# Retention mask in halves with the first state copied by ScalarE, and decay-step sums as high and low part products

### What does this kernel compute?

```python
# gated delta rule
g = -jnp.exp(a_log) * jax.nn.softplus(a + dt_bias)
gcum = jnp.cumsum(_scalar_chunks(g), axis=-1)
diff = gcum[..., :, None] - gcum[..., None, :]
decay = jnp.exp(jnp.where(causal, diff, -jnp.inf))
...
# retention
inner = jnp.einsum('nbhij,nbhjv->nbhiv',
                   jnp.einsum('nbhik,nbhjk->nbhij', qc, kc) * d_mat, vc)
kv = jnp.einsum('nbhck,nbhcv->nbhkv', kc * zeta, vc)
def step(r, inp):
    inner_c, qx_c, kv_c = inp
    o = inner_c + jnp.einsum('bhck,bhkv->bhcv', qx_c, r)
    r = r * chunk_gamma[:, None, None] + kv_c
    return r, o
```

### What was edited?

The tile of ones becomes fp32r (and is read as fp32 elsewhere). The decay steps are split in a high and a low part, VectorE makes two products with the triangle instead of one, and TensorE makes two fp32r products for each bank instead of one fp32 product. In retention, VectorE applies the mask in two halves, each with its own signal, and ScalarE instead of VectorE copies the first state.

```diff
-        ONES = at("ones", [P, P], F32, G + 512)
+        ONESR = at("ones", [P, P], F32R, G + 512)
+        ONES = ONESR[:, :].bitcast(F32)
+        GUH = at("decay_steps_hi", [P, NB * H, P], F32R, AR + 40960)
+        GUL = at("decay_steps_lo", [P, NB * H, P], F32R, AR + 32768)
+        SMR = at("small_r", [P, 12, 16], F32R, G + 7264)
+        GGH = SMR[:, 5, :]
+        GGL = SMR[:, 4, :]
...
 # ScalarE, ret_out(h), after the copy of the keys
+                act.wait_ge(rk_filled, RK_FILLED0 + 2 * h + 2)
+                nc.scalar.activation(RST[:, 0, :], PS[:, 7, 0:P], ACT.Copy).then_inc(rk_copied, 1)
...
 # VectorE, ret_scores(h)
-                v.tensor_tensor(RS[:, :, :], PS[:, 5, :].rearrange("p (c i) -> p c i", c=NB),
-                                DR[:, h, 0:P].unsqueeze(1).broadcast_to([P, NB, P]), MUL).then_inc(rs_ready, 4)
+                for c in (0, 2):
+                    v.tensor_tensor(RS[:, c:c + 2, :], PS[:, 5, c * P:(c + 2) * P].rearrange("p (c i) -> p c i", c=2),
+                                    DR[:, h, 0:P].unsqueeze(1).broadcast_to([P, 2, P]), MUL).then_inc(rs_ready, 2)
                 dve.wait_ge(rk_filled, RK_FILLED0 + 2 * h + 2)
-                v.tensor_copy(RST[:, 0, :], PS[:, 7, 0:P]).then_inc(rs_ready, 1)
+                dve.wait_ge(rk_copied, RK_COPIED0 + 2 * h + 2)
...
 # VectorE, unit 12
-                    v.tensor_tensor(T[:, :, :], UPPER.unsqueeze(1).broadcast_to([P, 16, P]), lastdim(GG), MUL) \
-                        .then_inc(gu_ready, 1)
+                    step(v.tensor_copy(GGH, GG))
+                    step(v.tensor_tensor(GGL, GG, f32(GGH), SUB))
+                    v.tensor_tensor(GUH[:, :, :], UPPER.unsqueeze(1).broadcast_to([P, 16, P]), lastdim(f32(GGH)),
+                                    MUL).then_inc(gu_ready, 1)
+                    v.tensor_tensor(GUL[:, :, :], UPPER.unsqueeze(1).broadcast_to([P, 16, P]), lastdim(f32(GGL)),
+                                    MUL).then_inc(gu_ready, 1)
                     dve.wait_ge(g_copied, 1)
...
 # TensorE, ret_head(h)
                 def cross(c):
-                    pe.wait_ge(rs_ready, 7 * h + 4 + c)
+                    if c == 1:
+                        pe.wait_ge(rk_copied, RK_COPIED0 + 2 * h + 2)
+                    else:
+                        pe.wait_ge(rs_ready, 6 * h + 3 + c)
...
-                pe.wait_ge(rs_ready, 7 * h + 4)
+                pe.wait_ge(rs_ready, 6 * h + 2)
                 value(0)
                 for c in range(1, NB):
+                    if c == 2:
+                        pe.wait_ge(rs_ready, 6 * h + 4)
                     value(c)
...
 # TensorE, after unit 13
-                    pe.wait_ge(gu_ready, 1)
+                    pe.wait_ge(gu_ready, 2)
                     mm(PS[:, 4, 0:16], UPPER, GG, start=True, stop=True).then_inc(gc_filled, 1)
                     for c in (1, 2, 3, 0):
                         if c == 0:
                             pe.wait_ge(gc_ready, 1)
-                        ins = mm(PS[:, 4 + c, :], ONES[:, :],
-                                 T[:, 4 * c:4 * c + 4, :].rearrange("p h i -> p (h i)"), start=True, stop=True)
+                        mm(PS[:, 4 + c, :], ONESR[:, :],
+                           GUH[:, 4 * c:4 * c + 4, :].rearrange("p h i -> p (h i)"), start=True, stop=False)
+                        ins = mm(PS[:, 4 + c, :], ONESR[:, :],
+                                 GUL[:, 4 * c:4 * c + 4, :].rearrange("p h i -> p (h i)"), start=False, stop=True)
```

More of the change, by code:

```diff
@@ L1532, in ret_scores @@
                 dve.wait_ge(rs_filled, 4 * h + 4)
-                v.tensor_tensor(RS[:, :, :], PS[:, 5, :].rearrange("p (c i) -> p c i", c=NB),
-                                DR[:, h, 0:P].unsqueeze(1).broadcast_to([P, NB, P]), MUL).then_inc(rs_ready, 4)
+                for c in (0, 2):
+                    v.tensor_tensor(RS[:, c:c + 2, :], PS[:, 5, c * P:(c + 2) * P].rearrange("p (c i) -> p c i", c=2),
+                                    DR[:, h, 0:P].unsqueeze(1).broadcast_to([P, 2, P]), MUL).then_inc(rs_ready, 2)
                 dve.wait_ge(rk_filled, RK_FILLED0 + 2 * h + 2)
-                v.tensor_copy(RST[:, 0, :], PS[:, 7, 0:P]).then_inc(rs_ready, 1)
+                dve.wait_ge(rk_copied, RK_COPIED0 + 2 * h + 2)
                 for c in (1, 2):
-                    dve.wait_ge(rs_ready, 7 * h + 4 + c)
+                    if c == 2:
+                        dve.wait_ge(rs_ready, 6 * h + 5)
                     v.scalar_tensor_tensor(out=RST[:, c, :], in0=RST[:, c - 1, :],
@@ L2436, in ret_head @@
                 pe.wait_ge(upd_done, updated)
-                pe.wait_ge(rk_copied, RK_COPIED0 + h + 1)
+                pe.wait_ge(rk_copied, RK_COPIED0 + 2 * h + 1)
                 for j in range(3):
@@ L2610, in _ @@
                         pe.wait_ge(ro_ready, heads)
-                        pe.wait_ge(rs_ready, 7 * heads)
+                        pe.wait_ge(rs_ready, 6 * heads)
                     level(LEVEL_AT[u])
@@ L2616, in _ @@
                 if u == 24:
-                    pe.wait_ge(rs_ready, 28)
+                    pe.wait_ge(rs_ready, 24)
                     pe.wait_ge(upd_done, 16)
```

### What does the profiler show before the change?

How to read it: one execution, slowest core, us unless ns; L and a number is a source line. 1 busy time by engine, 2 the same in 40 slices (tenths; PEclk the granted TensorE clock), 3 DMA queues, 4 the chain that set the end, 5 groups by cost and what they waited for, 6 DMA issues and landing times.

```text
span 1069.5 us, 16330 instructions
## 1 busy us (share of the span) xinstructions
PE 1061.2 (99%) x5966; PEld 871.7 (82%) x5966; DVE 718.7 (67%) x1030; ACT 465.9 (44%) x813; POOL 518.8 (49%) x387
## 2 busy tenths in 40 slices
PE   9999999999999999999999999999999999999997
PEld 7788888888888888888888888877788788888886
DVE  4887988248656666666685556458654678886863
ACT  6335411647443333333334445245554644344663
POOL 5445442233544444444456666533347677532551
PEclk9999999999999999999999999999999999999999
DMA  8963630520332323232323325322124322212222
GB/s 219 168 94 66 93 72 10 158 79 16 120 102 79 118 78 118 78 111 85 108 79 108 95 83 162 86 79 79 40 79 119 94 58 67 80 40 80 79 80 78
DMA packets 101773, 97.33 MB, mean 91 GB/s; under 512 B 4944, under 2 KB 95824, under 8 KB 101328
## 3 DMA queue, kind: packets, MB, share of 16 engines
q1 hardware_dynamic: 101424, 95.97, 32.3%
q10 hardware_dynamic: 288, 0.52, 0.1%
HBM read 94.38 MB, written 2.10 MB: 90 GB/s over the span
## 4 chain that ended last, share of the span: by engine, by line
PE 97%; DVE 1%; DMA 0%; ACT 0%; issue 0%; DVEq 0%; ACTq 0%
PE ps L2172 27%; PE ps L2174 27%; PE ps L2173 27%; PE ps L2789 4%; PE ps L2723 1%; PE ps L2734 1%; PE ps L2711 1%; PE ps L2474 1%; PE ps L2247 1%; PE ps L2486 1%; PE ps L2250 1%; PE ps L2253 1%; PE ps L2421 0%; DMA x_t<-in_x 0%; PE ps L2771 0%; PE ps L2517 0%
## 5 line engine op out<-in xcount | busy, mean ns | idle before, releaser
L624 POOL TENSOR_TENSOR w_lo<-raw,w_hi 128x512 fp32r<-128x512 f32 (+2 forms) x327 | 445.0, 1374 | 509.6 <-ACT w_hi L771 466.6
L771 ACT ACTIVATE w_hi<-raw 128x512 fp32r<-128x512 f32 x278 | 171.2, 627 | 180.6 <-PE ps L2174 165.3
L2172 PE MATMUL ps<-x_a,w_hi 128*128 128x512 f32 x592 | 238.2, 402 | 0.2 <-DVE x_a L1380 0.2
L2174 PE MATMUL ps<-x_a,w_lo 128*128 128x512 f32 x592 | 230.8, 390 | 0.0
L2173 PE MATMUL ps<-x_a,w_hi 128*128 128x512 f32 x592 | 230.7, 390 | 0.0
L2172 PE MATMUL ps<-x_b,w_hi 128*128 128x512 f32 x416 | 162.2, 390 | 0.0
L2174 PE MATMUL ps<-x_b,w_lo 128*128 128x512 f32 x416 | 161.8, 389 | 0.0
L2173 PE MATMUL ps<-x_b,w_hi 128*128 128x512 f32 x416 | 161.8, 389 | 0.0
L2172 PEld LDWEIGHTS ps<-x_a,w_hi 128*128 128x128 f32 x592 | 111.2, 188 | 30.6 <-issue 5.9
L2173 PEld LDWEIGHTS ps<-x_a,w_hi 128*128 128x128 f32 x592 | 111.3, 188 | 23.8 <-issue 2.2
L2174 PEld LDWEIGHTS ps<-x_a,w_lo 128*128 128x128 f32 x592 | 111.1, 188 | 23.6
(11 more groups left out here) (407 smaller groups left out, 1673.8 us busy)
## 6 DMA issues: line engine op xcount, KB each, us to landing
raw<-in_w_up SPq DMA_DIRECT2D x44, 512.0 KB, 4.0
raw<-in_w_in SPq DMA_DIRECT2D x28, 512.0 KB, 7.8
raw<-in_c_w_in SPq DMA_DIRECT2D x24, 512.0 KB, 4.6
raw<-in_a_w_in SPq DMA_DIRECT2D x18, 512.0 KB, 4.2
raw<-in_w_down SPq DMA_DIRECT2D x16, 512.0 KB, 4.4
raw<-in_w_out SPq DMA_DIRECT2D x8, 512.0 KB, 4.0
raw<-in_c_w_out SPq DMA_DIRECT2D x8, 512.0 KB, 4.2
raw<-in_w_down SPq DMA_DIRECT2D x8, 384.0 KB, 3.4
```

The costliest lines, as they stand in the source:

```text
L624: nc.gpsimd.tensor_tensor(ring_half(WL, n), raw_half(n), f32(ring_half(WH, n)), SUB) \
L771: nc.scalar.activation(ring_half(WH, n), raw_half(n), ACT.Copy).then_inc(w_hi, 1)
L2172: mm(out, w_hi_, x_hi_, start=first, stop=False)
L2174: return mm(out, w_lo_, x_hi_, start=False, stop=last)
```

### How long did it take before?

| | us |
|---|---|
| time, median of 3 runs | 1071.06 (1070.56 to 1071.3) |
| the profiled execution's own time | 1071.28 |
| its span | 1069.5 |
| PE busy | 1061.2 (99%) |
| DVE busy | 718.7 (67%) |
| ACT busy | 465.9 (44%) |
| POOL busy | 518.8 (49%) |
| granted clock of TensorE, mean | 0.998 |
| share of PE in the chain that ended last | 97% |
| two fp32r products of a projection, start to start (97.19 and 97.42 us) | 0.23 |
| splits of weights on GpSimd (L624): one at 89.82 us | 2.90 |
| the same, four from 99.23 us | 6.99 together |
| TensorE begins the last weights of unit 15 | 105.24 |

### Did it help?

The edit hardly moved the run time (+0.15%).

The changed kernel takes 1072.29 us (median of 20 runs, 1071.47 to 1073.94); the kernel before, run 20 times as well, 1070.88 us (1069.97 to 1071.37). The ratio is 1.0015 with a 95% interval of 1.0009 to 1.0021: 1.4 us slower, a small difference and clear of the scatter.

The account below looks back on a forecast made before the run. TensorE, busy 99% of the span, was taken to bound the kernel where the change acts. Decay sums at about +0.2 us and retention gaining 0.3 us sum to -0.1 us: 1070.9 us, range 1069.8 to 1071.9.

Parts of the forecast that it names:

- Two fp32r products cost 1.8 us where the fp32 products cost 3.43: Decay-step sums on TensorE: eight fp32r products take 1.8 us against 3.43 us for four fp32 products; 1.6 us looks free.
- The copy moves by 1.9 us, and the last bank ends 0.2 us later: Decay-step sums: VectorE's copy moves from 93.79 to about 95.7 us, the last bank's end from 96.2 to 96.45; about +0.2 us.
- GpSimd's later splits take 1.75 us each, with over 1 us of room: Weight splits behind L651, which moves back about 2 us: at 1.75 us each they leave TensorE over 1 us of room.
- the way to slower that was named and set aside: Four GpSimd weight splits at 2.9 us each, the second ending near 107 us, wanted near 106; 1072.8 us; slower, chance 0.04.
- Retention gives 0.08 us a head, 0.3 us in all: Four retention heads: first cross product starts near 150.1 us against 150.19; about 0.08 us a head, 0.3 us in all.

Follow-up runs that it names:

- run 20: Not a label but a count: the unchanged kernel before was launched 20 times, median 1070.88 us (1069.97 to 1071.37).

### Why was the prediction wrong?

The prediction was 1070.9 us (1069.8 to 1071.9) and no change, with a forecast sum of -0.1 us; measured were 1072.29 us against 1070.88, or +1.4 us. Its main idea held: the cheaper products on TensorE gain nothing, since TensorE must wait for a small copy that stands behind the added work in VectorE's queue. It went wrong in the size of that wait, and in what else hangs on the same queue.

The main cause of the outcome is VectorE's queue after unit 12, which the second 128x2048 product makes longer. In what follows, a kernel's "lateness" at a place is the distance of that place in its trace from the small product after unit 13, less the same distance in the kernel before; the first level of the inverse is the place at 143.51 us in the kernel before. With nothing changed but that product done a second time, and TensorE's four fp32 products left as they were, the stream was 1.58 us late at the first level of the inverse, and the kernel took 1072.15 us against 1071.10. With the decay sums alone in high and low parts it was 1.51 us late, and the kernel took 1072.65 us against 1070.81. The retention part alone gave 0.59 us back in its trace (1070.24 against 1070.81 us). Together that is +0.92 us, and with TensorE's wait for the copy filled by products that change nothing, so that the clock held, the whole change was 0.92 us late in its trace and +1.00 us in its median. A low clock in some launches adds to it. No run made VectorE's queue shorter again with the new products on TensorE in place: the one meant to do it, with the low product moved to GpSimd, left the queue as long, so the cause is shown by adding the product and not by taking it away.

Point by point:

- **Two fp32r products cost 1.8 us where the fp32 products cost 3.43.** Right: 0.23 us from start to start. When ScalarE made the copy, so that nothing held the eight products up, TensorE was 1.61 us early in unit 14, and all of it was lost in three later waits (1.32, 0.46 and 0.71 us of idle TensorE).
- **The copy moves by 1.9 us, and the last bank ends 0.2 us later.** This term was mis-sized. The copy came 2.8 us later (1.18 us after the small product before, 3.97 us after it now), and the stream was 1.10 us late at the query-key products where the clock held. I had priced the diagonal's product at its old 2.29 us. It took 3.38 us, because GpSimd's split of weights now began ahead of it instead of behind it and VectorE stood until that was done: the split ended at 91.31 us and the product 2.16 us later. In the kernel before it was the other way round: the diagonal's product ran from 89.26 to 91.55 us, and it was the split, begun at 89.82 us, that took 2.90 us, where the one before it (at 81.83 us) took 1.30. With the low product moved to GpSimd, the same 2.29 us product on VectorE took 5.08 us and ended 2.15 us after GpSimd's, and the copy came no earlier than in the changed kernel. The Trainium skill (SBUF — State Buffer, section "SBUF: two separate sides") says that VectorE with two inputs in SBUF and GpSimd contend for one pair of ports, and that the one that starts first keeps it for the whole instruction while the other is blocked. The traces agree with that rule in all three cases.
- **GpSimd's later splits take 1.75 us each, with over 1 us of room.** The size did not hold: the four splits took 6.99 us together in the kernel before, 9.02 us in the changed kernel and 11.08 us with the decay sums alone, close to the 2.9 us each of the way to slower that was named and set aside. (The 1072.8 us given for that way does not follow from the 107 and 106 us beside it, which make about 1 us.) The first two splits were still in time there, since TensorE was itself 1.1 us late. What the step left out is the chain behind them. The last mask product on VectorE releases two more splits, these free a raw buffer, and the transfer into it was issued 2.35 us later than before with the decay sums alone (counted from the small product). The weights that it brings are missing at about 133 us. That wait adds 0.41 us (lateness 1.10 to 1.51 us with the decay sums alone; 1.08 to 1.49 us with the wait for the copy filled). With the copy made on ScalarE it was larger (0.71 us of idle TensorE), and 0.46 us at 105.5 us came in besides.
- **Nothing was said of the clock.** The wait for the copy leaves TensorE idle for 2.43 us. In the profiled execution of the changed kernel the granted clock then stood at 0.52 for 3.5 us, and the lateness at the query-key products was 2.73 instead of 1.10 us; the wait for weights at 133 us vanished in turn, since TensorE came later than the weights. In the profiled executions of two other kernels with an idle time of 2.44 us the clock held. With that idle time filled, the median difference was +1.0 us instead of +1.4. The single launches point the same way: in the three kernels with the idle time of 2.4 us, 15 of 42 launches were more than 1.9 us over the median of the kernel before, all with a mean granted clock of 0.998 or less (which some shorter launches have too); in the four experiments without it none of 44 was (the longest was 1.75 us over), and in the kernel before 2 of 74. No trace of those long launches was kept, so that the clock made them is likely and not shown; how much of the median it makes is not settled either.
- **Retention gives 0.08 us a head, 0.3 us in all.** The mechanism was right and the size was too small: 0.20, 0.15, 0.08 and 0.16 us, 0.59 in all. I had allowed 0.1 us for each of the two signals around ScalarE's copy; in the first head it began 0.03 us after the last product of the states ended, and the first cross product's weights 0.05 us after the copy. They thus came 0.19 us earlier than before, and not 0.09.
- **The chance of slower by over 0.2% was given as 0.04.** The measured ratio, 1.0015, is within 0.2%, in part by luck, since retention gave back twice what was forecast; it was the range that was too narrow for what was not read.

| kernel | lateness in its trace at about 240 us, before the last token block | difference of medians, us |
|---|---|---|
| the changed kernel (with the low clock) | 2.09 | 1.41 |
| decay sums alone | 1.51 | 1.84 |
| retention alone | -0.58 | -0.57 |
| changed, wait for the copy filled with products | 0.92 | 1.00 |
| changed, copy on ScalarE | 1.03 | 1.08 |
| changed, low product on GpSimd | 0.99 | 1.42 |
| before, triangle's product twice | 1.59 | 1.05 |

Each ratio is known to about 0.1% (1 us) either way, so the medians only bear out the pattern; its shares come from the traces, one for each kernel.

### What carries over to other kernels?

Before work is moved off a busy engine, follow the queue of the engine that gets the new work to every signal that it gives, the ones that release transfers included: here the last consumer stood 19 us further on. Price VectorE's and GpSimd's operations from rows in which the other engine is in the same state, since a change of who starts first moved one product from 2.29 to 3.38 us. And when a wait replaces work on TensorE, count the clock as well as the wait.

### What did the runs show of the hardware?

- VectorE's 128x2048 product of two tiles took 2.29 us by itself, 3.38 us when a split on GpSimd had begun before it, and 5.08 us behind GpSimd's 128x2048 product; that one, begun 0.17 us after another product of VectorE's, took 5.59 us, where the mask `lb` of the same shape took 3.6 us elsewhere in the kernel. A split on GpSimd took 1.30 us at 81.83 us in the kernel before, and 2.90 us when VectorE's product had begun before it. Each time it was the one that began second that took longer; where that was VectorE's product, it ended 2.14 to 2.16 us after GpSimd's had.
- About the same idle time of TensorE, 2.43 to 2.44 us, was followed by a stretch of 3.5 us at a granted clock of 0.52 in one profiled execution of three, and by full clock in the other two. At the low clock the fp32r products of the projections were 0.43 us apart, at full clock 0.23 us. The Trainium skill (TensorE: Matmul & The Clock Gate, section "What's actually happening") says that the number of slow products at a kernel's start varies from run to run of the same kernel; what differs between the traces here is a stretch after an idle time in mid-kernel, so they are in line with it and do not test it.
